# A depthwise convolution of 31 taps: six passes on TensorE and seven taps on VectorE in place of eight passes

### Which function is being tuned?

```python
h = rms(x) * (1 + sc1) + sh1
a_val, a_gate, u, ga, gb = split(h @ w_in)            # 1024 -> 5 x 1024
a = a_val * sigmoid(a_gate)
conv = depthwise_conv(concat(hist30, a), conv_w) + conv_b    # 31 taps, causal, per channel
o_a = silu(layer_norm(conv) * ln_g + ln_b) @ w_conv_out
pooled = trailing_mean(u, windows 2, 4, 8, 16) - u
o_b = (pooled @ pool_mix * pool_scale) @ w_pool_out
x = x + g1 * ((sigmoid(ga) * o_a + sigmoid(gb) * o_b) @ w_out)
h2 = rms(x) * (1 + sc2) + sh2
x = x + g2 * (square(relu(h2 @ w_ff1)) @ w_ff2)       # 1024 -> 4096 -> 1024
y = rms(x) * final_g
```

### What does the change do?

In tiles 1 to 3 the shifts are 0, 6, 12 and 18 columns and TensorE sums 6 passes, which is taps 0 to 23; tile 0 keeps 8 passes. ScalarE, not VectorE, evicts the bank to cf with the bias. VectorE then adds taps 24 to 30 to cf in SBUF, one `scalar_tensor_tensor` a tap and chunk, two chunks in turn (`conv_taps`). Squares, sums and the layer norm have slots of their own, later ones: the means move from F1 slot 30 to F2 slot 15. Two small weight tables (cwl, cwv) are loaded at the start.

```diff
+
+PT = 6
+VT = CW - 4 * PT
...
 MULT_AT = {s: c for c, s in enumerate([("F1", 0), ("F1", 1), ("F1", 4), ("F1", 5), ("F1", 11), ("F1", 12), ("F1", 17), ("F1", 18)])}
 OUT_AT = {s: c for c, s in enumerate([("F1", 2), ("F1", 3), ("F1", 6), ("F1", 8), ("F1", 14), ("F1", 15), ("F1", 20), ("F1", 21)])}
-LN_MEAN_AT, LN_RS_AT = ("F1", 30), ("F2", 0)
-LN_AT = {("F2", 2 + 3 * c): c for c in range(NCH)}
+
+TAPS_AT = {s: p for p, s in enumerate([("F1", 14), ("F1", 18), ("F1", 24), ("F1", 28)])}
+SUM_AT = {s: c for c, s in enumerate([("F1", 23), ("F1", 24), ("F1", 29), ("F1", 30), ("F2", 4), ("F2", 5), ("F2", 9), ("F2", 10)])}
+LN_MEAN_AT, LN_RS_AT = ("F2", 15), ("F2", 16)
+LN_AT = {("F2", 17 + 2 * c): c for c in range(NCH)}
...
         def cwt(t, j):
 
-            return r2f[:, j * 1024:(j + 1) * 1024].rearrange("p (g m) -> p g m", m=32) if t == 0 else wq[(8 * t + j) % 3][:, :, :]
+            return r2f[:, j * 1024:(j + 1) * 1024].rearrange("p (g m) -> p g m", m=32) if t == 0 else wq[(8 * t + j) % 3][:, 0:4 * PT, :]
 
         def rep(t, p):
             return rep_odd if p % 2 else rep_even[t > 0]
 
         def cf_done(t, j):
 
-            return ("act_cf", j + 1) if t == 0 else ("dve_cf", 8 * (t - 1) + j + 1)
+            return ("act_cf", j + 1) if t == 0 else ("dve_tap", 8 * VT * (t - 1) + 2 * VT * (j // 2 + 1) - (j + 1) % 2)
...
-                for g in range(8):
+                n = PT if t > 0 else 8
+                for g in range(n):
                     for c in range(4):
-                        m = pe.matmul(psum[b][32 * c:32 * c + 32, 0:NT], lhsT=cwt(t, j)[:, 4 * g + c, :], rhs=rep(t, j // 2)[:, j % 2, c, g:g + NT], start=g == 0, stop=g == 7)
+                        m = pe.matmul(psum[b][32 * c:32 * c + 32, 0:NT], lhsT=cwt(t, j)[:, 4 * g + c, :], rhs=rep(t, j // 2)[:, j % 2, c, g:g + NT], start=g == 0, stop=g == n - 1)
                 m.then_inc(s["pe_conv"], 1)
-                give(b, *cf_done(t, j))
+                give(b, "act_cf", u + 1)
...
+                sh = PT if t > 0 else 8
                 for r in range(2 * hf, 2 * hf + (1 if t == 0 and hf == 1 else 2)):
                     for c in range(4):
-                        m = dve.tensor_copy(out=rep(t, p)[32 * r:32 * r + 32, :, c, :], in_=aext[32 * c:32 * c + 32, 2 * p:2 * p + 2, 8 * r:8 * r + AR])
+                        m = dve.tensor_copy(out=rep(t, p)[32 * r:32 * r + 32, :, c, :], in_=aext[32 * c:32 * c + 32, 2 * p:2 * p + 2, sh * r:sh * r + AR])
                 m.then_inc(s["dve_rep"], 1)
 
-            def conv_out(t, j):
-                q.wait_ge("in_vec", 16)
-                q.wait_ge("pe_conv", 8 * t + j + 1)
-                q.wait_ge("act_silu", 8 * t)
-                dve.tensor_scalar(out=cf[:, j, :], in0=psum[bank_at["conv", t, j]][:, 0:NT], scalar1=vecs[:, CONV_B, j:j + 1], scalar2=None,
-                                  op0=ALU.add).then_inc(s["dve_cf"], 1)
+            def conv_taps(t, p):
+
+                q.wait_ge("in_cwv", 16)
+                for i in range(2 * VT):
+                    j, k = 2 * p + i % 2, i // 2
+                    m = 8 * VT * (t - 1) + 2 * VT * p + i
+                    if k == 0:
+                        q.wait_ge("act_cf", 8 * t + j + 1)
+                    else:
+                        q.wait_ge("dve_tap", m - 1)
+                    dve.scalar_tensor_tensor(out=cf[:, j, :], in0=aext[:, j, 4 * PT + k:4 * PT + k + NT], scalar=cwv[:, j, k:k + 1], in1=cf[:, j, :],
+                                             op0=ALU.mult, op1=ALU.add).then_inc(s["dve_tap"], 1)
...
-                if (stage, i) in OUT_AT:
-                    conv_out(t, OUT_AT[stage, i])
                 if (stage, i) in COPY_AT:
                     conv_rep(t, COPY_AT[stage, i])
+                if (stage, i) in TAPS_AT:
+                    conv_taps(t, TAPS_AT[stage, i])
...
+            def conv_out(t, j):
 
                 q.wait_ge("in_vec", 16)
-                q.wait_ge("pe_conv", j + 1)
-                act.activation(out=cf[:, j, :], in_=psum[bank_at["conv", 0, j]][:, 0:NT], func=AF.Identity, bias=vecs[:, CONV_B, j:j + 1],
+                q.wait_ge("pe_conv", 8 * t + j + 1)
+                q.wait_ge("act_silu", 8 * t)
+                act.activation(out=cf[:, j, :], in_=psum[bank_at["conv", t, j]][:, 0:NT], func=AF.Identity, bias=vecs[:, CONV_B, j:j + 1],
                                scale=1.0).then_inc(s["act_cf"], 1)
...
                 if (stage, i) in OUT_AT:
-                    conv_sq(t, OUT_AT[stage, i])
+                    conv_out(t, OUT_AT[stage, i])
+                if (stage, i) in SUM_AT:
+                    conv_sq(t, SUM_AT[stage, i])
...
-                pool.tensor_tensor(out=cwt(u // 8, u % 8), in0=mask[:].unsqueeze(1).to_broadcast([128, 32, 32]),
-                                   in1=cwr[:, u % 8, :].unsqueeze(2).to_broadcast([128, 32, 32]), op=ALU.mult).then_inc(s["pool_wq"], 1)
+                n, src = (32, cwr) if u < 8 else (4 * PT, cwl)
+                if u >= 8:
+                    q.wait_ge("in_cwl", 16)
+                pool.tensor_tensor(out=cwt(u // 8, u % 8), in0=mask[:].unsqueeze(1).to_broadcast([128, n, 32]),
+                                   in1=src[:, u % 8, :].unsqueeze(2).to_broadcast([128, n, 32]), op=ALU.mult).then_inc(s["pool_wq"], 1)
...
-                if 8 * t + j >= 5:
-                    weights_build(8 * t + j + 3)
+                if t == 0 and j >= 5:
+                    weights_build(j + 3)
                 if j == 7 and t < LAST:
                     conv_tail(t)
 
             def conv_slot(t, stage, i):
-                if 0 < t < NTILES and (stage, i) in OUT_AT:
-                    conv_chunk(t, OUT_AT[stage, i])
+                if not 0 < t < NTILES:
+                    return
+                if (stage, i) in OUT_AT:
+                    weights_build(8 * t + OUT_AT[stage, i] + 3)
+                if (stage, i) in SUM_AT:
+                    conv_chunk(t, SUM_AT[stage, i])
...
+
+    cwl = cw32[0:4 * PT].reshape(4, PT, NCH, 4, 32).transpose(0, 4, 2, 1, 3).reshape(128, NCH * 4 * PT)
+    cwv = cw32[4 * PT:CW].reshape(VT, NCH, 128).transpose(2, 1, 0).reshape(128, NCH * VT)
```

More of the change, by code:

```diff
@@ L60 @@
 act_s2 act_lsq act_lrs act_silu act_slsq act_slrs act_ssilu act_r2 act_r2s act_merge
-dve_step dve_const dve_cfx dve_hodd dve_tn dve_shs dve_mod dve_a dve_atail dve_sa dve_saes dve_rep dve_cf dve_scf
+dve_step dve_const dve_cfx dve_hodd dve_tn dve_shs dve_tap dve_mod dve_a dve_atail dve_sa dve_saes dve_rep dve_scf
 dve_pool dve_su dve_spool dve_po dve_co dve_msum dve_spo dve_spls dve_x1 dve_x2 dve_sres dve_y dve_yg dve_sy
@@ L64 @@
 pool_step pool_mask pool_acc pool_wq pool_cacc pool_ctail pool_chain pool_spool pool_y pool_msum
-in_c in_bT in_xs in_cwr in_vec in_psc in_pm in_u in_x0 in_x1 in_sh0 in_sh1 in_sh2 in_sh3
+in_c in_bT in_xs in_cwr in_cwl in_cwv in_vec in_psc in_pm in_u in_x0 in_x1 in_sh0 in_sh1 in_sh2 in_sh3
 ring0 ring1 ring2 ring3 ring4 scr0 scr1 scr2 scr3 scr4 save0 save1 save2 save3 save4
@@ L190, in build_nc @@
     cwr_in = din("cwr", [128, NCH * 32])
+    cwl_in = din("cwl", [128, NCH * 4 * PT])
+    cwv_in = din("cwv", [128, NCH * VT])
     vec_in = din("vec", [128, 4 * NCH])
@@ L236, in build_nc @@
         cwr = sb("cwr_sb", [128, NCH, 32], BF16)
+        cwl = sb("cwl_sb", [128, NCH, 4 * PT], BF16)
+        cwv = sb("cwv_sb", [128, NCH, VT])
         mask = sb("mask", [128, 32], BF16)
@@ L1259, in conv_rep @@
                 m.then_inc(s["act_rep"], 1)
-            def conv_out(j):
+            def conv_out(t, j):
                 q.wait_ge("in_vec", 16)
-                q.wait_ge("pe_conv", j + 1)
-                act.activation(out=cf[:, j, :], in_=psum[bank_at["conv", 0, j]][:, 0:NT], func=AF.Identity, bias=vecs[:, CONV_B, j:j + 1],
+                q.wait_ge("pe_conv", 8 * t + j + 1)
+                q.wait_ge("act_silu", 8 * t)
+                act.activation(out=cf[:, j, :], in_=psum[bank_at["conv", t, j]][:, 0:NT], func=AF.Identity, bias=vecs[:, CONV_B, j:j + 1],
                                scale=1.0).then_inc(s["act_cf"], 1)
@@ L1428, in hook_A0 @@
                 if j >= 4:
-                    conv_out(j - 4)
+                    conv_out(0, j - 4)
                     conv_sq(0, j - 4)
@@ L1435, in hook_U0 @@
                 if j < 4:
-                    conv_out(4 + j)
+                    conv_out(0, 4 + j)
                     conv_sq(0, 4 + j)
@@ L1716, in pool_program @@
             pool.dma_start(out=flat(cwr[:]), in_=cwr_in).then_inc(s["in_cwr"], 16)
+            pool.dma_start(out=flat(cwl[:]), in_=cwl_in).then_inc(s["in_cwl"], 16)
             fetch(RING)
@@ L1893, in sync_program @@
             sp.dma_start(out=psc[:], in_=psc_in).then_inc(s["in_psc"], 16)
+            sp.dma_start(out=flat(cwv[:]), in_=cwv_in).then_inc(s["in_cwv"], 16)
             ada(SC1, 0)
@@ L2034 @@
     cwr = cw32.reshape(4, 8, NCH, 4, 32).transpose(0, 4, 2, 1, 3).reshape(128, NCH * 32)
```

(4 more changed lines are left out.)

### What does the profiler show before the change?

How to read it: one execution, slowest core, us unless ns; L and a number is a source line. 1 busy time by engine, 2 the same in 40 slices (tenths; PEclk the granted TensorE clock), 3 DMA queues, 4 the chain that set the end, 5 groups by cost and what they waited for, 6 DMA issues and landing times.

```text
span 1143.0 us, 18839 instructions; the slowest of 8 cores (1127.3 to 1143.0 us)
## 1 busy us (share of the span) xinstructions
PE 1034.6 (91%) x6818; PEld 491.9 (43%) x6940; DVE 474.5 (42%) x775; ACT 484.2 (42%) x810; POOL 429.0 (38%) x386
## 2 busy tenths in 40 slices
PE   0597668999999999789999999999999999989996
PEld 0453334444455554334444444444444444434442
DVE  0674444467921225035880225256931323430012
ACT  3265335355556225307456315345555243067401
POOL 6426841541543228323165128341541154220012
PEclk9998789999999999989999999999999999999998
DMA  9999999999899999977865989956977645434421
GB/s 180 188 165 182 170 179 208 220 196 175 146 156 167 167 191 220 244 214 162 190 135 137 229 196 284 256 180 146 214 199 179 200 184 188 160 110 162 157 74 73
DMA packets 40633, 205.36 MB, mean 180 GB/s; under 512 B 4016, under 2 KB 4400, under 8 KB 26544
## 3 DMA queue, kind: packets, MB, share of 16 engines
q0 software_dynamic: 20304, 77.01, 45.8%
q1 hardware_dynamic: 20240, 127.15, 33.4%
HBM read 238.24 MB, written 45.34 MB: 248 GB/s over the span
## 4 chain that ended last, share of the span: by engine, by line
PE 77%; DMA 15%; POOL 2%; issue 2%; DVE 2%; ACT 1%; POOLq 0%; SPq 0%; DVEq 0%; ACTq 0%
PE ps L653 19%; PE ps L630 19%; DMA ring<-wblk 9%; PE ps L529 5%; PE ps L474 5%; PE ps L479 5%; PE ps L577 4%; PE ps L554 4%; PE ps L404 4%; PE ps L598 4%; PE ps L509 3%; DMA ring<-wscr 2%; DMA yo<-xT 1%; DMA wscr<-ring 1%; PE ps L460 1%
## 5 line engine op out<-in xcount | busy, mean ns | idle before, releaser
L630 PE MATMUL ps<-s_t,ring 128*128 128x512 bf16 x964 | 220.9, 379 | 2.9 <-issue 1.4
L653 PE MATMUL ps<-r2f,ring 128*128 128x512 bf16 x998 | 220.3, 379 | 1.4
L1573 POOL TENSOR_TENSOR accN<-accN,tqn 128x512 f32<-128x512 f32 x82 | 104.7, 1277 | 253.9 <-ACT tqn L1215 250.8
L653 PEld LDWEIGHTS ps<-r2f,ring 128*128 128x128 bf16 x1024 | 99.6, 98 | 119.0
L1547 POOL DMA_DIRECT2D ring<-wblk x72 | 52.9, 736 | 254.9 <-PE ps L653 67.0
L630 PEld LDWEIGHTS ps<-s_t,ring 128*128 128x128 bf16 x1000 | 94.4, 98 | 118.1 <-issue 11.6
L1215 ACT ACTIVATE tqn<-xT 128x512 f32<-128x512 f32 x84 | 52.2, 627 | 195.7 <-DVE xT L1060 151.5
L529 PE MATMUL ps<-h,ring 128*128 128x512 bf16 x498 | 113.8, 382 | 9.7 <-DMA ring<-wblk 8.9
L1396 ACT ACTIVATE ps<-ps 128x512 f32<-128x512 f32 x128 | 74.6, 583 | 105.0 <-PE ps L630 104.4
L1060 DVE SCALAR_TENSOR_TENSOR xT<-ps,modT,xT 128x512 f32<-128x512 f32 x32 | 24.0, 751 | 227.2 <-PE ps L653 227.2
L895 DVE COPY pooled<-aext 32x1040 bf16<-32x1040 bf16 x120 | 83.0, 691 | 1.7
(11 more groups left out here) (157 smaller groups left out, 1282.9 us busy)
## 6 DMA issues: line engine op xcount, KB each, us to landing
ring<-wblk POOLq DMA_DIRECT2D x72, 1024.0 KB, 19.7
ring<-wscr SPq DMA_DIRECT2D x68, 1024.0 KB, 6.4
wscr<-ring SPq DMA_DIRECT2D x32, 1024.0 KB, 11.9
xT<-xin SPq DMA_DIRECT2D x8, 1024.0 KB, 12.0
yo<-xT SPq DMA_DIRECT2D x12, 512.0 KB, 5.8
yo<-cf SPq DMA_DIRECT2D x8, 256.0 KB, 2.9
ncs_old<-sconv SPq DMA_DIRECT2D x1, 1664.0 KB, 18.7
xT<-shist POOLq DMA_DIRECT2D x4, 352.0 KB, 39.1
```

The costliest lines, as they stand in the source:

```text
L630: m = pe.matmul(psum[b][:, 0:NT], lhsT=wcol(slot, k, jj), rhs=s_t[:, k, :], start=k == 0, stop=k == 7)
L653: m = pe.matmul(psum[b][:, 0:NT], lhsT=slot[:, k * 128:(k + 1) * 128], rhs=r2f[:, k * 512:(k + 1) * 512], start=k == 0, stop=k == 31)
L1573: pool.tensor_tensor(out=accN[:, :], in0=accN[:, :], in1=tq[i % 2][:, :], op=ALU.add).then_inc(s["pool_acc"], 1)
```

### How fast was the old version?

| | us |
|---|---|
| median of 3 runs | 1135.78 (1135.28 to 1142.26) |
| the profiled execution, its own time | 1144.48 |
| its span, slowest core (core 6) | 1143.0 |
| the other cores' spans | 1127.3 to 1137.9 |
| TensorE matmul busy | 1034.6 (91%) |
| VectorE busy | 474.5 (42%) |
| ScalarE busy | 484.2 (42%) |
| GpSimd busy | 429.0 (38%) |
| one `scalar_tensor_tensor` of L945 (both tensors in SBUF), least, median, most | 0.677, 1.452, 1.644 |

### Did it help?

About level: a run takes 0.46% less time than it did.

The changed kernel takes 0.9954 of the time of the kernel before, interval 0.9939 to 0.9969 (20 runs each; medians 1133.79 and 1137.38 us). That is 5.2 us less, 3.5 to 6.9. Some of the 40 runs fell in a disturbed state of one die and are left out of the ratio; the medians contain them. The profiled execution's slowest core (core 4) had a span of 1132.7 us, the others 1120.9 to 1131.2.

A forecast was written before the change was run, and what follows sets the result against it. The prediction took TensorE to set the time from tile 1 on: 1135.8 - 10.4 (fewer passes) + 6 (stalls for the means in tiles 2 and 3) + 2 (stored weight block) gives 1133 us, range 1125 to 1148.

The forecast's parts named there:

- TensorE's saving, 10.4 us: Conv chunks on TensorE from tile 1 on: six passes for eight save 0.43 us a chunk, 10.4 us over 24 chunks.
- Taps end 81 us after F1's start in tile 2 (638 after 557): VectorE, tile 2: taps start near 592, take 38 us free plus 8 us lost, and end near 638.
- The free time of a tap: VectorE: a tap takes 0.68 us, the least of the nearest existing instruction's line; 38 us for 56 taps.
- VectorE loses 8 us beside GpSimd: Tile 2's 56 taps on VectorE: 8 us lost beside GpSimd, on top of 38 us free time.
- The strongest case for slower: GpSimd slows every tap to 1.15 us: 64 us of taps, 19 us stall in each of two tiles, about 1165 us.
- TensorE waits 3 us for the means in tiles 2 and 3, none in tile 1: TensorE in F2, at the layer norm's means: 3 us stall each in tiles 2 and 3; none in tile 1, whose F1 is longer.
- sums ready near 652 and wanted near 651: Tile 2's F2: layer norm sums ready near 652; TensorE wants the mean after 3.75 output chunks, near 651.
- The chain from the residual through two squares to eight adds: After tile 2's last tap: one residual, two squares, four chunks of two GpSimd adds and one other add, 13.5 us.
- 2 us of tile 1's gain lost to TensorE's wait for a stored weight block: Tile 1: TensorE waits 11.0 us for a block transferred on busy queues, losing about 2 us of its 3.4 us gain.

### Why was the prediction right in its outcome, and where its steps failed?

The forecast was a small gain, 1133 us after 1135.8 (2.8 us less) with a range of 1125 to 1148. Measured were 5.2 us less (ratio 0.9954, 0.9939 to 0.9969), 1133.79 us by the median. That the two figures in microseconds nearly meet is partly chance: over its own 20 runs the kernel before had 1137.38.

**The main cause.** TensorE saves 24 times 0.44 us, 10.6 us, and about half arrives. What is lost is lost mostly in tile 2, where VectorE runs 56 taps back to back, each reading two tensors in SBUF. A weight build on GpSimd, 1.5 us otherwise, lasted 19.9 us until the last tap was done; behind it came GpSimd's first sum, ScalarE's square (a wait of 7.4 us) with F1's relus behind it, and TensorE waited 2.1 us. F2 then took 59.3 us, or 61.0 on the cores whose granted clock fell after the wait, in place of 57.0. With that build and two more moved behind the sums, every core took 57.0 and the kernel was at 0.9912 of before. With the taps left out it was at 0.9897. The kernel before with nothing changed but the squares, sums and layer norm of the convolution, moved to the later slots, was at 0.9988, so the later slots are not the main cause. With the taps' second tensor in PSUM, builds and sums beside them ran at their usual length and F2 of tile 2 took 57.0 us, so the second tensor in SBUF is what holds GpSimd.

**TensorE's saving, 10.4 us: right.** The chunk went from 1.86 to 1.42 us. It holds F1 of every tile: A to F2 became 5.2 to 5.4 us shorter, 1.7 of which are the two means that moved to F2.

**Taps end 81 us after F1's start in tile 2 (638 after 557): wrong by 14 us.** They ended 67 us after it (615.1 after 548.4). The free time of a tap was right, 38.4 us for 56 of them in tile 3. The start was missed by 8 us: I took only the evictions' 2.9 us off VectorE. But the copies ahead of the taps shrank too, from 33.7 to 26.2 us for 48 of them. The last 16, before and changed:

```profile
579.07 15.44 DVE L895 COPY pooled<-aext 32x1040 bf16<-32x1040 bf16 x16
```

```profile
566.66 8.73 DVE L907 COPY pooled<-aext 32x1040 bf16<-32x1040 bf16 x16
```

Before, GpSimd's sums and builds ran beside these without a pause from 579 to 590 us; in the changed kernel the sums come later. That VectorE was held by them is what the two timelines suggest; no run tried it alone. The taps began 27 us after F1's start, not 35.

**VectorE loses 8 us beside GpSimd: the wrong way round.** This came from a line of the kernel before (L945) that met GpSimd's adds and took up to 1.64 us for 0.68. Those long ones began while a GpSimd add was at work; one that began 0.22 us before GpSimd's, at 446.9, took 0.678 us. In a stream without gaps it was mostly GpSimd that waited: 39.6 us of taps, 1.2 more than in tile 3, against 18.4 us lost by one build. The strongest case for slower, each tap at 1.15 us, rested on the same reading; the median tap took 0.740 us.

The Trainium skill says on the page "SBUF — State Buffer", in the section "Who interferes with whom", that a VectorE instruction with two SBUF inputs contends with a GpSimd instruction that reads SBUF, and one with at most one SBUF input, outside VectorE's 2-port modes, does not. The trace agrees: with the second operand moved to PSUM two builds took 2.90 us together inside the same stream. The Trainium skill adds on the same page, in the section "SBUF: two separate sides", that whichever of the two starts first has the shared port pair for the whole instruction and the other is blocked. Here the measurement goes further, and it decides: the build was blocked through some 27 instructions (596.5 to 615.1 at 0.69 us each), though two earlier builds at 576.8 and 580.1 got through in 2.0 us.

**TensorE waits 3 us for the means in tiles 2 and 3, none in tile 1: wrong.** The forecast's own numbers did not give it either: sums ready near 652 and wanted near 651 make 1 us. There was no such wait in tiles 2 and 3 and one of 0.5 us in tile 1. The chain from the residual through two squares to eight adds was there, but it started from a residual at 625 that TensorE's first chunk of F2 released, not from the last tap, so it was done by 642, 4 us before TensorE came to the means. The wait that did arise sat 21 us earlier, in F2's first chunk, which needs the last squares of F1. The forecast followed the sums forward to the means alone. That ScalarE's square waits for GpSimd's first sum, with F1's relus behind it in the same queue, was no term of it.

**2 us of tile 1's gain lost to TensorE's wait for a stored weight block: not settled.** Tile 1 kept 2.8 of its 3.5 us up to U. From U to the next A the eight cores took 88.8 to 102.7 us before and 88.8 to 97.9 after, and one execution of each shows no rule. The wait makes the slowest core slow in either kernel; how the change moves it stays open. Without the taps the spread was 88.6 to 91.1, with the taps and the three builds late 88.6 to 96.1, which may be chance.

That the total came near is luck. The forecast took 8 us off TensorE's saving: 6 in waits for the means that did not come, and 2 for a weight block. Measured were about 5 us off it: 2.3 to 4.0 in F2 of tile 2 for another reason, 0.7 in tile 1, and a rest between the tiles that stays open.

### What carries over to other kernels?

When work goes from TensorE to VectorE, ask of each new VectorE instruction how many of its tensors lie in SBUF, and what GpSimd has queued at that time. A dense stream with two held GpSimd until it ended, for 8 to 20 us, so give VectorE's stream to slots where GpSimd has nothing that others await, or move GpSimd's work that is not yet needed behind it: three weight builds in other slots brought the ratio to the kernel before from 0.9954 to 0.9912. Then follow the in-order queues one step further: the wait reached TensorE through an engine that was itself idle for 7.4 us.

### What did the runs show of the hardware that was not expected?

- Whether GpSimd got in beside back-to-back taps with two tensors in SBUF went by how far into the stream it began, alike on all eight cores, in the changed kernel and with the three builds late. Builds and sums that began 1.4 to 5.1 us after the first tap ran at once, in 1.4 to 2.0 us (1.26 to 1.48 alone); the longest tap took 1.96 us. Those that began 13.4 us after it, or more, ended 1.1 to 1.3 us after the last tap: sums of 8.4, 8.6 to 8.8 and 9.0 us, builds of 4.1 and 19.9 us. None began in between, and no run shows why the early ones got in. With the second tensor in PSUM a sum that began 13.4 us into the stream took 1.26 us. In tile 1 of core 4:

```profile
341.19 20.66 DVE L920 SCALAR_TENSOR_TENSOR cf<-aext,cwv_sb,cf 128x512 f32<-128x512 bf16 x28
```

```profile
344.94 1.43 POOL L1617 TENSOR_TENSOR acc<-cf 128x512 f32<-128x512 f32 x1 [2.59 <-ACT tqc L1291]
346.34 1.71 POOL L1618 TENSOR_TENSOR acc<-tqc 128x512 f32<-128x512 f32 x1
...
354.58 8.39 POOL L1617 TENSOR_TENSOR acc<-acc,cf 128x512 f32<-128x512 f32 x1 [2.06 <-ACT tqc L1291]
```

- TensorE idle for 2.1 us in two pieces (0.7 and 1.3 us) was followed on cores 1, 2, 4 and 7 by a stretch at a lower granted clock (0.61 over 4 us on core 4), and on cores 0, 3, 5 and 6 by none. F2 of tile 2 took 61.0 us on the first four and 59.3 to 59.4 on the others, so a short wait cost 1.6 us more on half of the cores.
